# Reordering the pooling layer at the start of a four-layer encoder kernel

**Profile.** The page is one execution under the profiler, slowest core; times in us unless marked ns, Lnnn a source line. Parts: engine busy times, 40 slices in busy tenths (PEclk is TensorE's granted clock), DMA queues, the critical chain, the costliest instruction groups (busy, mean ns, idle before and its releaser), DMA issues.

```text
span 2080.7 us, 24651 instructions
## 1 busy us (share of the span) xinstructions
PE 1984.4 (95%) x8690; PEld 1589.0 (76%) x8690; DVE 1323.5 (64%) x2066; ACT 1055.9 (51%) x1793; POOL 86.7 (4%) x113
## 2 busy tenths in 40 slices
PE   9999999999899999999999999899999999899996
PEld 7667778887788788777878778777778888688784
DVE  2476555655676777785865776767556565577754
ACT  5363545554344444765764756644545555344432
POOL 0011000000000110010000110011000000000110
PEclk7999999999999999999999999999999999999998
DMA  3333424437733443343223343234423345833353
GB/s 146 102 111 115 179 93 150 167 121 284 259 96 94 129 167 102 102 148 105 92 72 101 113 151 92 72 118 146 162 107 142 136 167 202 328 97 97 117 172 106
DMA packets 81193, 283.95 MB, mean 136 GB/s; under 512 B 9616, under 2 KB 9744, under 8 KB 74160
## 3 DMA queue, kind: packets, MB, share of 16 engines
q1 hardware_dynamic: 60944, 228.62, 31.9%
q10 hardware_dynamic: 12448, 28.60, 4.3%
q0 software_dynamic: 7680, 25.17, 3.8%
HBM read 213.08 MB, written 69.27 MB: 136 GB/s over the span
## 4 chain that ended last, share of the span: by engine, by line
PE 82%; DVE 7%; DMA 4%; ACT 3%; issue 3%; ACTq 0%; SPq 0%; POOL 0%; DVEq 0%
PE bank L756 7%; PE bank L758 7%; PE bank L757 7%; PE bank L964 4%; PE bank L963 4%; PE bank L965 4%; PE core L915 4%; PE core L913 4%; PE core L963 4%; PE bank L913 4%; PE bank L915 4%; PE core L964 4%; PE core L914 4%; PE bank L914 4%; PE core L965 4%
## 5 line engine op out<-in xcount | busy, mean ns | idle before, releaser
L1720 DVE TENSOR_TENSOR w_lo<-raw,w_hi 128x1024 fp32r<-128x1024 f32 x148 | 186.6, 1262 | 186.6 <-ACT w_hi L1189 184.5
L1189 ACT CAST w_hi<-raw 128x1024 fp32r<-128x1024 f32 x148 | 155.1, 1049 | 190.5 <-PE core L965 56.4
L1366 ACT CAST h_hi<-h_raw 128x512 fp32r<-128x512 f32 x178 | 110.3, 620 | 268.2 <-PE bank L965 113.6
L756 PE MATMUL bank<-x_hi,w_hi 128*128 128x512 f32 x560 | 228.5, 408 | 16.3 <-issue 15.7
L758 PE MATMUL bank<-x_hi,w_lo 128*128 128x512 f32 x560 | 222.9, 398 | 0.0
L757 PE MATMUL bank<-x_lo,w_hi 128*128 128x512 f32 x560 | 222.5, 397 | 0.0
L1971 DVE TENSOR_TENSOR h_lo<-h_raw,h_hi 128x512 fp32r<-128x512 f32 x178 | 122.8, 690 | 120.9 <-ACT h_hi L1366 120.3
L963 PE MATMUL bank<-h_hi,w_hi 128*128 128x512 f32 x424 | 170.9, 403 | 14.8 <-DVE h_lo L1971 14.8
L964 PE MATMUL bank<-h_lo,w_hi 128*128 128x512 f32 x424 | 171.8, 405 | 0.0
L965 PE MATMUL bank<-h_hi,w_lo 128*128 128x512 f32 x424 | 169.5, 400 | 0.0
L963 PE MATMUL core<-h_hi,w_hi 128*128 128x512 f32 x352 | 141.8, 403 | 7.2 <-DVE y L2032 7.2
(11 more groups left out here) (293 smaller groups left out, 4466.5 us busy)
## 6 DMA issues: line engine op xcount, KB each, us to landing
raw<-weights SPq DMA_DIRECT2D x148, 512.0 KB, 3.4
h_pair_dram<-y SPq DMA_DIRECT2D x24, 1792.0 KB, 6.6
h_raw<-h_pair_dram SPq DMA_DIRECT2D x168, 256.0 KB, 2.8
w<-second_pairs SPq DMA_DIRECT2D x32, 768.0 KB, 7.9
raw_odd<-first_pairs SPq DMA_DIRECT2D x12, 1024.0 KB, 7.1
raw<-first_pairs SPq DMA_DIRECT2D x12, 1024.0 KB, 7.1
x_scratch<-y POOLq DMA_DIRECT2D x40, 256.0 KB, 2.5
xold<-x_scratch POOLq DMA_DIRECT2D x40, 256.0 KB, 3.7
```

The source lines that it names most:

```text
L756: nc.tensor.matmul(o, a, hi(t), start=(k == 0), stop=False)
L1189: nc.scalar.copy(w_hi[:, ROW[u] * T:(ROW[u] + 2) * T], raw[:, (n % RAW) * BLK:(n % RAW + 1) * BLK]).then_inc(hi_ready, 1)
L1720: dve.tensor_tensor(w_lo[:, s], raw[:, (n % RAW) * BLK:(n % RAW + 1) * BLK], w_hi[:, s].bitcast(F32), ALU.subtract).then_inc(lo_ready, 1)
```

**Timings so far.**

| what | value |
|---|---|
| time, median of three runs (lowest, highest) | 2076.1 us (2073.2, 2082.15) |
| the profiled execution's own time, and its span | 2082.54 us, 2080.7 us |
| busy share of the span: TensorE, VectorE, ScalarE, GpSimd | 95%, 64%, 51%, 4% |
| mean granted clock of TensorE | 0.974 |
| share of the chain that ended last: TensorE, VectorE, DMA, ScalarE | 82%, 7%, 4%, 3% |
| mean of one step at 0 to 110 us on 128x512: scaling `step_t`, adding `y`, low part `x_lo` | 751 ns, 681 ns, 750 ns |

**Reference program.**

```python
def pool_mixer(h, w_grp, b, scale):      # h = rmsnorm(x, mix_pre_g[0])
    cs0 = cumulative sum of h over the tokens
    for g, w in enumerate((2, 4, 8, 16)):       # 256 channels per group
        parts.append((upper - lower) / count)   # mean of the last w tokens
    pooled = jnp.concatenate(parts, axis=-1) - hf
    y = jnp.einsum('bsgc,gcd->bsgd', pooled, w_grp)
    return (y + b) * scale
...
x = x + rmsnorm(pool_mixer(rmsnorm(x, mix_pre_g[0])), mix_post_g[0])
x = x + rmsnorm(sq_relu_mlp(rmsnorm(x, ffn_pre_g[0])), ffn_post_g[0])
```

**Modification.** SyncE instead of ScalarE issues the loads of the tokens and bands, with the pooling weights ahead of the second half's tokens; the old input of the first half lands whole in a tile of its own (`x_first`), and GpSimd stores the new one. ScalarE runs one square root early and takes the second half's token squares between the first half's tiles. VectorE adds up the eight squares of the first norm, and TensorE multiplies only their sum by ones. The second half's means use six PSUM banks instead of three, `RESIDUAL_LOW` says beside which residual tile each low part is taken, and `SECOND_POOL` and `POOL_TAKEN` give the new order on TensorE and ScalarE (W, H: means and their high parts; T: total and root of the first norm; G, P: groups and their results; S, Q: sums and squares of the second norm). One stretch of `keep_clock` goes, the other is cut from 12 to 9.

```diff
-SECOND_POOL = ("W3 W4 W5 W6 W7 G0 G1 G2 G3 S0 S1 S2 S3 S4 S5 G4 G5 S6 S7 G6 G7").split()
+SECOND_POOL = "W0 T W1 W2 W3 W4 W5 W6 W7 S0 S1 G0 G1 S2 S3 G2 S4 G3 S5 S6 S7 G4 G5 G6 G7".split()
+POOL_TAKEN = "H0 T H1 H2 H3 H4 Q0 H5 Q1 H6 H7 Q2 Q3 P0 P1 Q4 P2 Q5 Q6 P3 Q7".split()
+RESIDUAL_LOW = {0: (1,), 1: (2,), 2: (3,), 3: (4,), 4: (5,), 7: (6, 7)}
+TOKENS_BESIDE = {1: 0, 3: 1, 5: 2, 6: 3}
...
+        def window_bank(half, k):
+            if half == 0:
+                return core[k % 3]
+            return (core[0], core[1], core[2], bank[0], bank[1], bank[2], core[0], core[1])[k]
...
+            for c in range(CPH):
+                tokens(0, c)
+            sp.dma_start(band_consts, bands_in).then_inc(bands_in_s, 16)
             loads(0, POOL_BLOCKS)
+            for c in range(CPH):
+                tokens(1, c)
+            sp.dma_start(x_halo, x_tokens[0, CPH - 1]).then_inc(x_halo_s, 16)
+            sp.dma_start(x_first[:, :, :], x_in[0].rearrange("k p t -> p k t")).then_inc(x_first_landed, 16)
             mlp(0)
...
+            def sum_added():
+                pe.wait_ge(sq_added, KT - 1)
+                nc.tensor.matmul(core[3][:, :], ones[:, :], squares[KT - 1], start=True, stop=True).then_inc(sq_summed, 1)
...
-                pe.wait_ge(pooled_ready, KT * half + 2 * w + 2)
+                pe.wait_ge(pooled_ready, KT * half + max(2 * w + 2, 4 + d if half and d < 3 else 0))
...
-            keep_clock(core[3], 12)
+            keep_clock(core[3], 9)
...
-            for k in range(3):
-                window_tile(1, k)
-            sum_squares(0)
-            evacuated(pe, ("pool", 0, KT - 1))
-            keep_clock(bank[3], 9)
...
+            for k in range(KT):
+                xnew_store(pool, 0, k)
             for chain in CHAIN_RUNS:
...
+            act.dma_start(vecs[:, :], vecs_in).then_inc(vecs_in_s, 16)
+            act.dma_start(consts[:, :], consts_in).then_inc(vecs_in_s, 16)
+            act.wait_ge(consts_set, 1)
+            steps.finish(nc.scalar.activation(ssq[:, 1, 0:1], eps[:, :], ACT.Sqrt))
             for c in range(CPH):
-                act.dma_start(x_tok(0, c), x_tokens[0, c]).then_inc(x_tok_s[c], 16)
...
+                token_square(0, c)
+            token_root(0)
             for b in range(POOL_BLOCKS):
                 split_hi(b)
             act.wait_ge(vecs_in_s, 32)
             for k in range(KT):
                 pooled_high(0, k)
-            token_roots(1)
+                if k in TOKENS_BESIDE:
+                    token_square(1, TOKENS_BESIDE[k])
+            token_root(1)
...
             token_bands(1)
+            for k in range(1, KT):
+                dve.wait_ge(sq_ready, k + 1)
+                if k > 1:
+                    dve.wait_ge(sq_added, k - 1)
+                dve.tensor_tensor(squares[k], squares[k - 1], squares[k], ALU.add).then_inc(sq_added, 1)
+            pooled_low(1, 0)
             reciprocal_root(norms.pop(0))
-            add_residual(dve, steps, 0, lambda k: pooled_low(1, k))
+            def low(k):
+                for at in RESIDUAL_LOW.get(k, ()):
+                    pooled_low(1, at)
+            add_residual(dve, steps, 0, low)
```

More of the change, by code:

```diff
@@ L284, in build @@
                 sums = top.enter_context(nc.sbuf_tensor("sums", [P, 4, T], F32))
+            with ExitStack() as first:
+                x_first = first.enter_context(nc.sbuf_tensor("x_first", [P, KT, T], F32))
             with ExitStack() as front:
@@ L391, in build @@
         sq_summed = sem("square_summed")
+        sq_added = sem("square_added")
+        x_first_landed = sem("first_old_x_landed")
         hn0_part = sem("hn0_part_ready")
@@ L407, in build @@
         rstd_ready = sem("rstd_ready")
-        xold_landed = {w: [sem(f"xold_landed_{w}{i}") for i in range(2)] for w in ("act", "pool")}
+        xold_landed = [sem(f"xold_landed{i}") for i in range(2)]
         x_last_landed = sem("last_old_x_landed")
@@ L448, in build @@
         chain_lo = sem("chain_low_ready")
-        stored = {w: sem(f"x_stored_{w}") for w in ("act", "pool")}
-        out_stored = {w: sem(f"out_stored_{w}") for w in ("act", "pool")}
+        stored = {w: sem(f"x_stored_{w}") for w in ("first", "chain")}
+        out_stored = [sem(f"out_stored{h}") for h in range(HALVES)]
         dve_own = sem("dve_own")
@@ L506, in build @@
         ADD_END = {"P1": 4, "P2": 8, "P4": 12, "P5": 16, "P3": 20}
[L508 to L512, removed]
+        SUMMED = {0: 1, 1: 1 + KT, 2: 1 + 2 * KT, 13: 1 + 3 * KT}
+        def window_bank(half, k):
+            if half == 0:
+                return core[k % 3]
+            return (core[0], core[1], core[2], bank[0], bank[1], bank[2], core[0], core[1])[k]
         def evacuated(eng, key):
@@ L712, in mlp, with tokens @@
                         load(BLOCK["second", layer, 1, m])
+            def tokens(half, c):
+                sp.dma_start(x_tok(half, c), x_tokens[half, c]).then_inc(x_tok_s[half * CPH + c], 16)
+            for c in range(CPH):
+                tokens(0, c)
+            sp.dma_start(band_consts, bands_in).then_inc(bands_in_s, 16)
             loads(0, POOL_BLOCKS)
+            for c in range(CPH):
+                tokens(1, c)
+            sp.dma_start(x_halo, x_tokens[0, CPH - 1]).then_inc(x_halo_s, 16)
+            sp.dma_start(x_first[:, :, :], x_in[0].rearrange("k p t -> p k t")).then_inc(x_first_landed, 16)
             mlp(0)
@@ L717, in _ @@
             mlp(1)
-            sp.wait_ge(stored["pool"], 16 * KT * by(5)[1] + 16 * KT)
+            sp.wait_ge(stored["chain"], 16 * KT * 5)
             sp.wait_ge(y_added, ADDS + ADD_END["P5"])
@@ L762, in three_passes @@
                         after(k)
+            def sum_added():
+                pe.wait_ge(sq_added, KT - 1)
+                nc.tensor.matmul(core[3][:, :], ones[:, :], squares[KT - 1], start=True, stop=True).then_inc(sq_summed, 1)
             def window_tile(half, k):
[L766 to L770, removed]
+                w, o = k // 2, window_bank(half, k)
+                if half == 0 and k >= 3:
+                    pe.wait_ge(pooled_ready, k - 2)
+                elif half and k < 3:
+                    pe.wait_ge(pooled_ready, KT)
+                elif half and k < 6:
+                    bank_free(GROUPS["pool", 1, k - 3])
+                elif half:
+                    pe.wait_ge(pooled_ready, KT + k - 5)
                 for c in range(CPH):
@@ L1076, in _ @@
             pe.wait_ge(x_halo_s, 16)
-            for k in range(3):
-                window_tile(1, k)
-            sum_squares(0)
-            evacuated(pe, ("pool", 0, KT - 1))
-            keep_clock(bank[3], 9)
             for step in SECOND_POOL:
-                k = int(step[1])
-                if step[0] == "W":
-                    window_tile(1, k)
+                if step == "T":
+                    sum_added()
+                elif step[0] == "W":
+                    window_tile(1, int(step[1]))
                 elif step[0] == "G":
-                    pool_group(1, k)
+                    pool_group(1, int(step[1]))
                 else:
-                    sum_squares(1, [k])
+                    sum_squares(1, [int(step[1])])
             for layer in range(2):
@@ L1109, in xold_load @@
             (_, half), _, _, source = CHAINS[chain]
-            at = KT * chain + k
+            at = KT * (chain - 1) + k
             if at >= 2:
@@ L1114, in xold_load @@
             src = x_in[half, k] if source == "input" else x_scratch[half, k]
-            eng.dma_start(xold[:, at % 2, :], src).then_inc(xold_landed[by(chain)[0]][at % 2], 16)
+            eng.dma_start(xold[:, at % 2, :], src).then_inc(xold_landed[at % 2], 16)
         def xnew_store(eng, chain, k):
@@ L1120, in xnew_store, with add_residual @@
             if pre is None:
-                eng.dma_start(out[half, k], y[half][:, k, :]).then_inc(out_stored[by(chain)[0]], 16)
+                eng.dma_start(out[half, k], y[half][:, k, :]).then_inc(out_stored[half], 16)
             else:
-                eng.dma_start(x_scratch[half, k], y[half][:, k, :]).then_inc(stored[by(chain)[0]], 16)
-        def add_residual(eng, steps, chain, beside=None):
+                eng.dma_start(x_scratch[half, k], y[half][:, k, :]).then_inc(stored["chain" if chain else "first"], 16)
+        def add_residual(eng, steps, chain, low=None):
             (_, half), post, _, _ = CHAINS[chain]
             eng.wait_ge(rstd_ready, NORM_POST[chain] + 1)
+            old, landed = (x_last, x_last_landed) if chain else (x_first, x_first_landed)
             for k in range(KT):
-                at = KT * chain + k
-                last = chain == len(CHAINS) - 1
-                old = x_last[:, k, :] if last else xold[:, at % 2, :]
                 scaled = steps.begin(normed(eng, step_t[:, :], y[half][:, k, :], post + k))
-                if beside:
-                    beside(k)
+                if low:
+                    low(k)
```

(43 more changed lines are left out.)

**Effect.** The edit saved 1.6% of the run time.

The changed kernel takes 2043.81 us (median of four runs, 2042.68 to 2049.95) against 2079.03 us of the kernel before in the same sitting (four runs, 2073.2 to 2082.15): ratio 0.9839, 95% interval 0.9808 to 0.9869. That is 35 us less, 1.6% by the ratio. The mean granted clock, where it is on record, divides in the same way: 0.971 to 0.976 in the upper group, 0.978 to 0.981 in the lower.

A forecast was written before the change was run, and what follows sets the result against it. TensorE, 95% busy, was taken to bound the kernel. The gains summed to -32.5 us, taken as -30 for a possible clock drop in the second half's means, giving 2046 us, range 2032 to 2062.

The forecast's parts named there:

- Time won ahead of the MLP's first product arrives at the end whole: Whole kernel: work behind 109.62 us is an unchanged chain through TensorE, so time won before it should arrive whole.
- The start: Before the first mean: ScalarE's ten transfers and table load moved or done early, first mean at about 11 us, -5.5 us.
- The clock in the first means: First-half means, 16.85 to 39.23 us: about 14.5 us at full clock, -8 us if no long gap at the start.
- The first sum: Total of the first norm: adds follow the squares on VectorE, one product remains behind about 3 us wait, -6 us.
- The residual: Residual tiles: 2.9 us each, held by ScalarE's stores and loads, to about 2.2 us on VectorE alone, -6 us.
- Behind the residual: After the residual: second-half means already done and groups interleaved with the squares, -7 us.
- The clock in the second half's means: Seven tiles of means after TensorE idles for the sum: clock may drop, about 9 us longer, perhaps a third on the chain.

**Why the prediction was right in its time, and where its steps missed.**

The measured outcome, 2079.03 to 2043.81 us, comes from the pooling layer alone. Its main cause is a set of waits taken off the one chain that leads to the first product of the MLP, which started at 109.62 us before and at 72.85 us after in the traced executions; the 1970 us behind it did not change. About 26 us of this do not depend on TensorE's clock in the first means: against a traced execution of the old kernel that kept its clock the product started 25.9 us earlier, of which 12.2 us lie in the second half of the tokens, 8.85 us in the sum of the first norm and 3.7 us at the start. The other 11 us or so are TensorE's clock in the first means, and exist only against those executions of the old kernel that lost it.

**Time won ahead of the MLP's first product arrives at the end whole: right.** Behind that product the two traced executions took 1971.1 and 1970.0 us. With eight products for the sum put back, the root of the first norm was 5.26 us later, the first product of the MLP 5.25 us later, and the kernel took 2050.05 us.

**The start, 5.5 us expected for ScalarE's transfers and table load: 4.1 us.** The first mean started at 12.18 instead of 16.29 us. What ends it now is the landing of the tokens (7.27 us from their issue in the chain of waits), which I had not given a term. ScalarE issued twelve transfers there, not the ten I counted, and loaded a table twice, at 7.46 us ahead of the squares and at 13.46 us right before the root; now the only load runs at 1.65 us, off the path as expected. The Trainium skill (ScalarE: Activation LUTs, What ACT_TABLE_LOAD costs) gives about 1283 ns for such a load, and the trace agrees with 1.28 us. No run put the old start back, so these 4.1 us are read from the traces alone.

**The clock in the first means, 8 us expected: 9.7 us in the means, but not in every execution.** The mechanism was right: with three more products of ones in the old kernel, closing its idle stretch, the granted clock stayed at 1.00 and the kernel took 2070.72 instead of 2081.69 us; with three fewer in the changed kernel the clock fell to 0.50 and it took 2055.84 us. What I took for a fixed cost of the old kernel is one that comes and goes: three more traces of it, unchanged, had 1.00, 1.00 and 0.50 in the first means, at 2071.26, 2073.75 and 2084.49 us. The Trainium skill (TensorE: Matmul & The Clock Gate, Part 1, What's actually happening) says of the rise of the clock at a kernel's start that its moment varies from run to run. No trace here shows that rise, as the granted clock is 1.00 from 0 us on; what varies here is whether a fall comes. The groups behind the first means gained 1.6 us more, for which I had no term; 1.1 us of it remain against an old execution with its full clock, in which TensorE waited 0.86 us for a result that ScalarE took late, behind four squares of the second half's tokens.

**The first sum, 6 us expected: 8.8 us.** The term was too small mainly because I put in a wait of 3 us for ScalarE ahead of the one remaining product; it was 0.57 us. ScalarE takes a result and its square in 1.40 us, and its eighth square ended 1.5 us behind the last group on TensorE (38.19 and 36.70 us), while TensorE made one more tile of means. The adds in place of eight products give 5.25 us of the 8.8, as the run with the products put back showed; the rest is that one tile of means stands ahead of the sum instead of three.

**The residual, 6 us expected, for ScalarE's stores and loads: 9.1 us, and the reason was half right.** A tile went from 3.0 to 2.05 us, about 6.7 us over seven steps; most of the rest is the old kernel's last tile, which waited 2.74 us for its high part instead of 0.75, as ScalarE took two results of late groups first. With the old order of ScalarE and VectorE alone put back (but for the last tile), and no transfer on ScalarE, a tile took 2.62 us; with the stores on ScalarE as well, 3.00 us. So 0.57 us of each tile were the order in which the two engines waited for each other, and 0.38 us the stores. The loads did not show: the old kernel issued them beside the square (73.97 and 73.94 us), and without them on ScalarE a tile took the same 3.00 us.

**Behind the residual, 7 us expected as means are done early and groups stand between the squares: 3.4 us.** From the end of the last new tile to the second root it was 9.7 us before and 4.9 us after, and from that root to the first product 1.4 us more after than before (6.4 to 7.8 us), as the last groups on TensorE, and so ScalarE's results of them, now end after the norm is ready. Residual, tail and this together are the 12.5 us of the second half, 45.22 to 32.72 us from the first root to the first product of the MLP. Put back one after the other, in one traced execution each, the order of ScalarE and VectorE cost 2.0 us of them, the stores 4.3 (about 1 us of it a fall of the clock), and three banks with TensorE's old order and ScalarE's late last high part 6.0; that comes to 45.05 us, but with the clock lost in another place than in the old kernel. The last three were not tried apart.

**The clock in the second half's means, 9 us longer with 2.5 us on the chain expected: the step that failed.** I expected an idle wait ahead of them to drop the clock. The wait was 0.57 us, the seven tiles ran at 1.00, and the term is zero. By my own rows (22.4 us for eight tiles against 14.5) it would have been 7 us and not 9. The changed kernel's one fall in this stretch, between 73 and 77 us behind a wait of 2.19 us for the second norm, is no cost of the change: the old kernel has it too, from 111 to 114 us behind 3.62 us.

The terms came to 32.5 us and the prediction to 30; the traces show 36.8. That the time came out 2 us from the forecast of 2046 is in part luck. The start and the stretch behind the residual gave 5 us less than expected, the other terms 12 us more. And the old kernel's median lies between its two groups of times: against the lower (2071 to 2076 us) the change gains 27 to 32 us, against the upper (2081 to 2088 us) 38 to 45.

**What to carry to other kernels.**

When two engines hand tiles to each other, write down the ring of waits: here letting one run ahead of the other and taking the store out of the ring brought a tile from 3.0 to 2.05 us, though before neither engine was full (VectorE busy 3.77 and ScalarE 1.41 of the 5 us from 75 us on in the old kernel). A reduction whose last step is a product can be fed a sum that another engine made while it waited anyway (5.25 us here). And trace a kernel whose times fall into clusters more than once: a stage that looks like a fixed cost in one profile may be absent in the next.

**What the runs showed of the hardware that was not expected.**

Light work on TensorE, the means at 0.45 us per 128 tokens, kept the full clock once it was there and the means ran without gaps (12 to 25 us and 40 to 52 us in the changed kernel), but did not bring it back: in the kernel before it stayed at 0.50 from 19 us through all of the first means and came back between 42 and 43 us, when the groups had run since 39.07 us. And the length of the idle stretch does not decide by itself: ahead of the first means, 1.45 us left the clock at 1.00 in one execution of the old kernel, while 1.16 and 1.46 us lost it in two executions with the changed kernel's start, one in each of the runs with the stores on ScalarE again and with the old second half. So the changed kernel, whose traced execution had 0.99 us there, may lose it now and then too; its four times, 2042.68 to 2049.95 us, show no such loss, which is 12 us where it was forced with three products of ones fewer. What decided between these is open.
